# Attention with the value products ahead of the weight transpositions in each quarter step

### What is the reference?

```python
def block(qi):
    sc = jnp.einsum('bqhcd,bkhcd->bhcqk', qi, k, preferred_element_type=jnp.float32) * scale
    p = jax.nn.softmax(sc, axis=-1)
    w = p[:, :, 0] - lam * p[:, :, 1]
    return jnp.einsum('bhqk,bkhd->bqhd', w.astype(v.dtype), v)
...
o = _diff_attention(q, k, v, lam)
o = _rms_norm(o) * subln_g[l] * (1 - lambda_init)
f = _fourier_mix(u, w_fourier[l])
mixed = jnp.concatenate([o.reshape(b, s, ATTN_WIDTH), f], axis=-1)
```

### Which lines change?

In each quarter TensorE takes the value products directly after the scores and the weight transpositions behind them. The transpositions of y and z keep their place at the end of the quarter. No other engine's order is changed.

```diff
                 for g in range(4):
                     if live(N) and g % 2 < halves_of(N):
                         scores(N, g // 2, g % 2)
-                    if live(C) and g < w_items(C):
-                        turn_weights(C, g)
                     for m in range(QUADS):
                         if N in summed_at(m):
                             sum_values(m, 4 * (N - summed_at(m)[0]) + g)
+                    if live(C) and g < w_items(C):
+                        turn_weights(C, g)
                     for m in quads_with(turned_in, N) if g == 0 else ():
                         pe.wait_ge(osum_done, m + 1)
                         turn(("y", m), [o_sum[:, m % 2, i * P:(i + 1) * P] for i in range(4)])
```

### Where does the old version spend its time?

How to read it: one execution, slowest core, us unless ns; L and a number is a source line. 1 busy time by engine, 2 the same in 40 slices (tenths; PEclk the granted TensorE clock), 3 DMA queues, 4 the chain that set the end, 5 groups by cost and what they waited for, 6 DMA issues and landing times.

```text
span 3017.6 us, 39379 instructions
## 1 busy us (share of the span) xinstructions
PE 2896.1 (96%) x14244; PEld 2434.3 (81%) x14244; DVE 2148.4 (71%) x3100; ACT 1276.2 (42%) x2287; POOL 1402.0 (46%) x1104
## 2 busy tenths in 40 slices
PE   7999998999999998999799999999999999999996
PEld 3888886666666656888789999889999989999995
DVE  5666665988888865466766666667877666777767
ACT  3111113777777765466533323333333333333334
POOL 0233321011111125568645545576677466676655
PEclk9999999999999998999999999999999999999998
DMA  7444437121312106366532122242332233322322
GB/s 261 130 132 132 130 113 192 29 72 59 84 58 71 49 22 220 116 219 218 177 108 70 59 82 71 88 165 79 105 113 92 76 119 122 119 89 101 112 70 91
DMA packets 194061, 333.02 MB, mean 110 GB/s; under 512 B 15366, under 2 KB 102599, under 8 KB 193866
## 3 DMA queue, kind: packets, MB, share of 16 engines
q1 hardware_dynamic: 193868, 330.49, 34.0%
HBM read 250.72 MB, written 79.71 MB: 110 GB/s over the span
## 4 chain that ended last, share of the span: by engine, by line
PE 51%; POOL 3%; DVE 3%; DVEq 1%; issue 1%; DMA 1%; POOLq 1%; ACT 0%; SPq 0%; ACTq 0%
PE tail_bank L2316 9%; PE tail_bank L2318 9%; PE tail_bank L2317 9%; PE tail_bank L2340 6%; PE tail_bank L2341 6%; PE tail_bank L2342 6%; POOL tail_rounded L2046 2%; PE tail_bank L2251 1%; PE tail_bank L2249 1%; PE tail_bank L2250 1%; POOL tail_rounded L2056 1%; PE tail_bank L2190 0%; PE tail_bank L2198 0%; PE tail_bank L2191 0%; POOL tail_plain L2042 0%
## 5 line engine op out<-in xcount | busy, mean ns | idle before, releaser
L2046 POOL TENSOR_TENSOR tail_rounded<-tail_plain,tail_rounded 128x512 fp32r<-128x512 f32 x462 | 651.8, 1433 | 489.4 <-ACT tail_rounded L1827 488.9
L2316 PE MATMUL tail_bank<-tail_rounded 128*128 128x384 f32 x1848 | 620.3, 336 | 17.2 <-POOL tail_rounded L2056 9.4
L2318 PE MATMUL tail_bank<-tail_rounded 128*128 128x384 f32 x1848 | 619.1, 335 | 0.0
L2317 PE MATMUL tail_bank<-tail_rounded 128*128 128x384 f32 x1848 | 618.9, 335 | 0.0
L1827 ACT ACTIVATE tail_rounded<-tail_plain 128x512 fp32r<-128x512 f32 x462 | 271.6, 621 | 373.6 <-DVE tail_plain L2463 181.9
L2486 DVE TENSOR_TENSOR tail_plain<-tail_plain,tail_bank 128x384 f32<-128x384 f32 x462 | 247.7, 549 | 254.5 <-PE tail_bank L2318 192.1
L2316 PEld LDWEIGHTS tail_bank<-tail_rounded 128*128 128x128 f32 x1848 | 348.0, 188 | 21.7 <-issue 18.4
L2317 PEld LDWEIGHTS tail_bank<-tail_rounded 128*128 128x128 f32 x1848 | 348.1, 188 | 1.3
L2318 PEld LDWEIGHTS tail_bank<-tail_rounded 128*128 128x128 f32 x1848 | 347.9, 188 | 0.0
L1154 DVE TENSOR_REDUCE att_peak<-att_sc 128x1 f32<-128x1024 f32 x256 | 312.7, 1222 | 41.9 <-PE att_sc L966 34.8
L2340 PE MATMUL tail_bank<-tail_rounded 128*128 128x512 f32 x792 | 311.8, 394 | 20.7 <-issue 7.1
(11 more groups left out here) (286 smaller groups left out, 5138.9 us busy)
## 6 DMA issues: line engine op xcount, KB each, us to landing
tail_plain<-in_w_gu SPq DMA_DIRECT2D x132, 512.0 KB, 4.9
keep_ahead<-in_w_dn SPq DMA_DIRECT2D x66, 512.0 KB, 6.5
proj_ada<-in_w_ada SPq DMA_DIRECT2D x16, 1024.0 KB, 6.8
held_w_hi<-scr_qs_d SPq DMA_DIRECT2D x128, 128.0 KB, 2.9
scr_h_d<-tail_plain SPq DMA_DIRECT2D x63, 256.0 KB, 4.4
tail_plain<-scr_h_d SPq DMA_DIRECT2D x45, 256.0 KB, 3.9
proj_x_in<-in_x SPq DMA_DIRECT2D x18, 512.0 KB, 6.8
scr_att_d<-held_w_hi SPq DMA_DIRECT2D x36, 256.0 KB, 2.9
```

The source lines that it names most:

```text
L2046: nc.gpsimd.tensor_tensor(w_lo[:, j, :], operand(F, j), w_hi[:, j, :].bitcast(F32), ALU.subtract).then_inc(wlo_done, 1)
L2316: nc.tensor.matmul(dst, w_hi[:, j, cols], h_hi[j][:, k, :], start=(k == 0), stop=False)
L2317: nc.tensor.matmul(dst, w_hi[:, j, cols], h_lo[j][:, k, :], start=False, stop=False)
L2318: m = nc.tensor.matmul(dst, w_lo[:, j, cols], h_hi[j][:, k, :], start=False, stop=(k == 3))
```

### How long did it take before?

| | |
|---|---|
| median of three runs | 3020.32 us (3019.96 to 3029.18) |
| the profiled execution's own time | 3019.38 us |
| its span | 3017.6 us |
| PE busy over the span | 2896.1 us (96%) |
| DVE, ACT, POOL busy | 2148.4, 1276.2, 1402.0 us |
| mean granted TensorE clock | 0.986 |

### What did the forecast say?

The prediction took TensorE to bound attention. Stalls of 1.95 us in 18 groups, 35 us, less 10 us given back, net 25, plus 2 us elsewhere, gave 3047 us, 8 in 10 between 3030 and 3066.

### Faster or slower?

The kernel now needs 0.77% more time.

The changed kernel takes 3045.16 us (3043.2 to 3045.36, 4 runs) beside 3020.14 us for the kernel before (4 runs): a ratio of 1.0077, 95% interval 1.0063 to 1.0091, so 25 us slower. The profiled execution spans 3043.6 us (before 3017.6).

A forecast was written before the change was run, and what follows sets the result against it.

The forecast's parts named there:

- The rival: In all 256 quarters, the weights' later copy holds up exponentials and scores; old order at y and z stays above 3035 us.
- TensorE bounds the stage: In attention TensorE is busy 99.35 of 100 us, so a wait put into its order is paid almost in full.
- The three stalls: In each group of four steps, waits at z, y and the first value product: 1.95 us per group.
- the uncovered ring ahead of z: z follows the weight transpositions at once; the copy ends 0.80 us after them, a stall of 0.80 us.
- that ahead of y: At y's transposition the copy already ended 0.15 us too late before; the added stall is about 0.65 us.
- the wait for the copied sums: A group's first value product waits for the previous group's sums, whose copy queues behind the last weights' copy: 0.5 us.
- The number of groups: The stalls of 1.95 us come in each of 18 groups, 35 us.
- What is given back: Weight transpositions after y and z waited some 0.28 us each for the ring; value products now cover that, 10 us.
- stalls elsewhere: Short stalls at places other than the three named, 2 us added to the net 25 us.
- The other side: At these places ScalarE catches up, exponentials being late anyway; only vanished ring waits are felt: 3010 us, no separate chance given.

### Why was the prediction right, and where its terms were off?

**The cause.** Attention goes in steps of four quarters each. In every quarter TensorE transposes finished weights into one PSUM buffer, the ring, and ScalarE copies them out; some quarters then transpose the copied sums (y) or the normed sums (z) through the same ring. The change made the kernel 25 us slower (ratio 1.0077, 1.0063 to 1.0091) because in those quarters the two transpositions now follow each other with no work of TensorE between. The value products used to run while ScalarE copied the weights out; now TensorE stands still until that copy is done. The trace of the changed kernel shows it as a wait of the ring for the copy of the weights, 19.5 us in 25 times between 560 and 1080 us, before 1.9 us. This is some 21 of the 28 us by which the quarters with y and z grew. The other 7 us are in the quarters with y alone: the copy of the sums queues on ScalarE behind the weights copied late in the quarter ahead, and TensorE's first value product waits for it.

Two runs bear it out. With the new order in the quarters with y and z alone the kernel took 1.0062 times as long as before (1.0045 to 1.0078); with the old order restored in them alone the ratio fell to 1.0017 (1.0006 to 1.0028). The rival, a small loss in every quarter by ScalarE's later copies, is refuted: the 173 quarters from 557 us on that neither have y or z nor follow them took 2.250 us in the mean before and 2.252 after.

**TensorE bounds the stage.** The prediction took every wait put into TensorE's order as time lost. It held: its busy time fell from 99.35 to 95.17 us per 100, and the steps with scores grew by 27.7 us for some 28 us of longer quarters with y and z.

**The three stalls.** The prediction priced the uncovered ring ahead of z at 0.80 us, that ahead of y at 0.65 and the wait for the copied sums at 0.5. By the lengths of the quarters, z cost 0.86 us (2.77 to 3.63). For y the growth of 1.21 us (3.00 to 4.21) divides in two. With the new order in the quarters of y and z only, the quarter with y took 3.72 us: 0.72 us for the uncovered ring. In the changed kernel with the sums copied out earlier it took 3.71 us, which is 0.50 us less: the wait for the sums. With the old order in y's quarter and the new one around it, it took 3.48 us, 0.48 more than before, though its own order was the old one: ScalarE comes late out of the quarter ahead. So the mechanism and each size were right to 0.07 us. The ring's turn in a quarter with z is 1.38 us from the first transposition to the next use: the copy starts 0.64 us after it, takes 0.60, and TensorE goes on 0.14 us later. The prediction's 0.80 us left out the 0.14; what the quarter grew by is less than the two together, because z's ring had a small gap before too: there z starts 0.94 us behind the value products, which take 0.86 us where nothing waits behind them.

**The number of groups.** The prediction multiplied by 18. Only 14 groups have their y, and 13 their z, while scores of the sample are still computed; the others fall into the drain behind the last score, which became 1.5 us shorter. The stalls were 28 us, not 35.

**What is given back.** The prediction returned 10 us, for 0.28 us at each of 36 weight transpositions that waited for the ring behind y and z. This term was five times too large: the quarter after y fell only from 2.29 to 2.23 us and the one after z from 2.30 to 2.23, 1.9 us for all 27. The 0.28 us was idle time of the weight load, while the score matmul ahead was still at work, as these lines of the kernel before show:

```profile
887.00 0.40 PE L966 MATMUL att_sc<-held_w_hi 128*128 128x512 f32 x1
...
887.24 0.42 PEld L974 LDWEIGHTS att_ring<-keep_ident,att_e 128*128 128x128 f32 x4 [0.28 <-ACT att_y L1074]
```

The two wrong terms, 7 us too many stalls and 8 us too much given back, cancel. The prediction's net of 25 us, and 27 with 2 us for stalls elsewhere (3047 us), is so near the measured 25 by luck: the mechanism was right, but not every term of the sum.

**The other side.** The prediction's strongest case against itself was 3010 us: ScalarE catches up at y and z because the exponentials are late anyway. ScalarE does have such room in ordinary quarters: its waits ahead of the exponentials fell from 81.8 to 25.1 us and those ahead of the copies rose from 35.9 to 120.6, at no cost to TensorE. At y and z it could not catch up, since the next instruction of TensorE needs that very copy.

The Trainium skill, "Perfetto Trace Analysis", section "Matmuls", says that independent matmul groups should rotate through different PSUM banks so that copying one out overlaps the next. No run here rotates the ring; a second buffer was not tried. What the changed kernel's trace shows is the case without it: with one buffer and nothing between, a gap of 0.78 us in the mean repeats at each of the 25 y and z between 560 and 1080 us.

### What carries over to other kernels?

When two passes through one PSUM buffer follow each other on TensorE, look for the work that lies between them. Price an exchange by the part of the buffer's turn that loses its cover: here the turn was 1.38 us from the first transposition to the next use, 0.44 us of it the transpositions themselves, and uncovering it cost 0.72 to 0.86 us. Count that at each place where the buffer is used twice in a row, not on the average. Ask also what the later copy pushes back in the copying engine's own queue: a quarter of the loss came from there, and a quarter step in the old order became 0.48 us longer because the one ahead of it had the new. Count only the places where the waiting engine has something to lose: 27 here, not 36.

### What was not expected of the hardware?

Idle time ahead of weight loads says little about TensorE. In the changed kernel the weight-load unit sat idle for 132.9 us ahead of the loads for the weight transpositions (line 974), 45.2 us before, while ordinary quarters did not become longer. The profile puts 128.0 of the 132.9 us down to "issue", a wait for nothing that it shows. The distance from one score matmul to the same one a quarter later, 2.22 us in the most common case of both orders, told what was lost.
